# Eight RMS norms of a decoder step: sums of squares with tokens on partitions, and a spread by products with the unit matrix

## Chip, cores and metric

The kernel runs on one core of one Trainium2 chip. The metric is the device time of one execution in microseconds (us); three runs of the kernel before took 1191.6, 1191.7 and 1192.0 us, median 1191.7. A difference of under about 0.2% (2.4 us) cannot be told from no change.

## What is computed

One inference step of a two-layer decoder for 256 prompt tokens and 8 x 8 sample tokens (320 tokens in all, model width 1024) that share all weights. Layer 1 mixes with a complex-diagonal state-space model, layer 2 with sparse attention; each is followed by a gated convolutional MLP. Around every sub-layer stands a norm ahead of it and one behind it:

```python
def rms_norm(x, g):
    x32 = x.astype(jnp.float32)
    y = x32 * lax.rsqrt(jnp.mean(x32 * x32, axis=-1, keepdims=True) + EPS)
    return (y * g.astype(jnp.float32)).astype(x.dtype)

h = modulate(rms_norm(x, p['norm_pre'][layer, 0]), shift, scale)
...
x = x + gate[:, None, :] * rms_norm(out, p['norm_post'][layer, 0])
```

The norm of the shared K/V projection and that of the attention mixer read the same x, so there are eight different row sums, one for each of the norms 0, 1, 2, 3, 4, 6, 7 and 8 of the program; norm 5 uses the result of norm 4.

## The kernel before

Activations lie with features on partitions: x, h and wk are tiles of 128 partitions x 8 tiles k x 320 tokens. The order of work is written out by hand, one program for each engine, with semaphores between them; nothing reorders it later.

One norm r goes through four engines. ScalarE squares the tiles k into h (line 934). TensorE multiplies a 128 x 128 matrix of ones with the squares (lines 515, 560, 562); the sum over the 1024 features of each of the 320 tokens then stands in PSUM bank 7 on all 128 partitions, so that it needs no spreading. ScalarE takes the root of that 128 x 320 tile (line 944, tile rroot), VectorE its reciprocal (line 1451, tile rinv), and VectorE multiplies with rinv.

There are two forms of the sum. Norms 0, 2, 4 and 7 (ahead of a sub-layer) call `sums(r)`: eight products of 320 columns, one as soon as each square is there. Norms 1, 3, 6 and 8 (behind a sub-layer) have most squares added by VectorE first, at the end of `dense`, and take two products. Norms 1 and 2, 3 and 4, 6 and 7 follow one another directly: `added` (VectorE) scales by rinv and adds to x tile by tile, ScalarE squares x behind it, TensorE sums, and then `modulated` (VectorE and ScalarE) makes the input of the next matrix products, first tile first. Those products (`product`, lines 487, 488, 491) wait for it.

TensorE's program around the norms: `modulation(j)` is a set of eight fp32 products (line 504; the profile shows each fp32 product as two instructions, so 16) on one chunk of the modulation weights. At the start stand modulation 0 to 2, sums(0), modulation(3), sixteen transposes of the state-space input matrix (line 599, semaphore `bt_mm`), sixteen products with a single column each (`page_bias`, line 610), and then a loop of 16 units (`inputs_of`, `hidden`, a modulation, `hidden_part`, line 647). In the first two units SyncE loads the pages of the compressed cache (line 435) only after `bt_mm` has come four times, and then, in the same queue, the weights of the next modulations (line 394). Later, modulation(25) stands ahead of norm 1's sum, modulation(26) behind it and ahead of sums(2), and modulation(27) between sums(2) and the first MLP.

Of the kernel before, what the change touches and what calls it, by code (L numbers as in the profile page):

```python
# [16 lines left out]
P = 128  # L17
D, SEQ, DB, DS, PAST, PAGE = 1024, 256, 8, 8, 1024, 128
# [14 lines left out]
NPJ = KVH * 2  # L33
NMOD0 = 4
SPLIT, PIECE = 3, 8
SKEW = 2
RING = 3
SLOT = 4096
# [13 lines left out]
def build_step(nc, dram):  # L52
# [8 lines left out]
    with ctx:  # L61
        sems = {}

        def S(name):
            if name not in sems:
                sems[name] = ctx.enter_context(nc.semaphore(name))
            return sems[name]

        def sb(name, cols, dt=F32, rows=P):
            return ctx.enter_context(nc.sbuf_tensor(name, [rows, cols], dt))  # L70
# [43 lines left out]

        mod = sb("mod", 112 * NB)[:, :].rearrange("p (m b) -> p m b", b=NB)
        silc = sb("silc", KT * 32)[:, :].rearrange("p (k b) -> p k b", b=32)
        rinv = sb("rinv", T)[:, :]
        rroot = sb("rroot", T)[:, :]
        kcT = sb("kcT", NB * 2 * NC)[:, :].rearrange("p (b e n) -> p b e n", b=NB, e=2)
        vc = sb("vc", NB * 256)[:, :].rearrange("p (b n) -> p b n", b=NB)  # L120
        cmp_bias = sb("cmp_bias", 2)[:, :]
# [7 lines left out]

        def bank(i):  # L130
            return PS[:, i, :]

        def table(t, cols):
            out, at = {}, 0
# [341 lines left out]
        def _(pe):  # L476
# [16 lines left out]
            def modulation(j):  # L493

                if j in aside:
                    pe.wait_ge(S(f"aside{j}"), 16)
                    w = aside[j].rearrange("p (k g n) -> p k g n", k=2, g=4)
                else:
                    w = arrived(pe, f"mod{j}").rearrange("p (k g n) -> p k g n", k=2, g=4)
                if j % 4 == 0 and j >= 4:  # L500
                    pe.wait_ge(S("mod_wide"), j // 4)
                for k in range(2):
                    for g in range(4):
                        mm = pe.matmul(PS[32 * g:32 * g + 32, 5, :], silc[:, 2 * (j % 4) + k, :], w[:, k, g, :],  # L504
                                       start=(j % 4 == 0 and k == 0), stop=(j % 4 == 3 and k == 1))
                mm.then_inc(S("mod_mm"), 1)

            def sums(r):

                for k in range(KT):  # L510
                    sum_of(r, k)

            def sum_of(r, k):
                pe.wait_ge(S("sq"), KT * (nth_norm[r] - 1) + k + 1)
                mm = pe.matmul(PS[:, 7, 0:T], C["ones"], h[:, k, :], start=(k == 0), stop=(k == KT - 1))  # L515
                if k == KT - 1:
                    mm.then_inc(S("sum"), 1)

            def h_ready(r):
                pe.wait_ge(S("hp"), KT * nth_mod[r])  # L520
# [2 lines left out]
            def dense(tag, chunks, kt, src, per, banks, ev, ready, norm=None, beside=None, ahead_of_sum=None):  # L523


                m = 0
                if kt == KT:
                    for step in range(KT + 2 * SKEW):
                        for i in range(3):
                            k = step - SKEW * i  # L530
                            if not 0 <= k < KT:
                                continue
                            if i == 0:
                                pe.wait_ge(S(ready[0]), ready[1] + k + 1)
                            mm = product(PS[:, banks[i], 0:T], chunks[0], KT * i + k, src, k, k == 0, k == KT - 1)
                            if k == KT - 1:
                                mm.then_inc(S(f"{tag}_mm"), 1)
                    for i in range(2):
                        if beside is not None:
                            beside(i)  # L540
                for name in chunks:
                    for i in range(per):
                        if kt == KT and m < 3:
                            m += 1
                            continue
                        if m >= len(banks):
                            pe.wait_ge(S(ev), m - len(banks) + 1)
                        for k in range(kt):
                            if m == 0:
                                pe.wait_ge(S(ready[0]), ready[1] + k + 1)  # L550
                            mm = product(PS[:, banks[m % len(banks)], 0:T], name, kt * i + k, src, k, k == 0, k == kt - 1)
                        mm.then_inc(S(f"{tag}_mm"), 1)
                        if beside is not None and m >= 1:
                            beside(m - 1)
                        m += 1
                if ahead_of_sum is not None:
                    modulation(ahead_of_sum)
                if norm is not None:
                    pe.wait_ge(S("sq_added"), (KT - 2) * nth_dense[norm])
                    pe.matmul(PS[:, 7, 0:T], C["ones"], h[:, 0, :], start=True, stop=False)  # L560
                    pe.wait_ge(S("sq"), KT * nth_norm[norm])
                    pe.matmul(PS[:, 7, 0:T], C["ones"], h[:, KT - 1, :], start=False, stop=True).then_inc(S("sum"), 1)

            def split_of(r):
                return "h_lo", KT * (nth_split[r] - 1)
# [27 lines left out]
                modulation(j)  # L593
            sums(0)
            modulation(NMOD0 - 1)
            pe.wait_ge(S("bx_done"), 4)
            for q in range(16):
                e, f = q // 8, q % 8
# [96 lines left out]
            dense("glu", ["glu0", "glu1"], KT, gb, 4, (0, 1, 2, 3), "glu_ev", ("g_lo", 0), norm=1, ahead_of_sum=25)  # L695
            modulation(26)
            sums(2)
            modulation(27)
            ffn(0)


            sums(4)
            dense("kv", ["kv0", "kv1", "kv2"], KT, hb_kv, 4, (0, 1, 2, 3), "kv_ev", split_of(4))

            def rotated(i, src):
# [219 lines left out]
            finished(len(jobs) - 1)  # L925
            dense("o", ["o0", "o1"], KT, ob, 4, (0, 1, 2, 3), "o_ev2", ("o_lo", 0), norm=6)
            sums(7)
            ffn(1)


        @block.scalar
        def _(act):
# [8 lines left out]

            def root(r):
                act.wait_ge(S("sum"), nth_norm[r])
                act.activation(rroot, PS[:, 7, 0:T], ACT.Sqrt, scale=1.0 / D, bias=eps).then_inc(S("root"), 1)

            def modulated(r, tile, dst=None):

# [482 lines left out]
        def _(dve):  # L1430
            chain, posted = [0], {}

            def link(ins):

                chain[0] += 1
                ins.then_inc(S("dve_chain"), 1)
                dve.wait_ge(S("dve_chain"), chain[0])
# [8 lines left out]
            def tt(out, a, b, op):  # L1446
                return dve.tensor_tensor(out, a, b, op)  # L1447

            def inverse(r):
                dve.wait_ge(S("root"), nth_norm[r])  # L1450
                link(dve.reciprocal(rinv, rroot))  # L1451

            def samples(v):
                return v[:, :, SEQ:T].rearrange("p k (b t) -> p k b t", b=DB)
# [4 lines left out]
            def modulated(r, tile, dst):  # L1459


                out = h if r == 0 else wk
                of_samples = [
                    lambda: link(tt(out[:, :, SEQ:T], x[:, :, SEQ:T], rinv[:, SEQ:T].unsqueeze(1).broadcast_to([P, KT, DB * DS]), ALU.mult)),
                    lambda: link(tt(samples(out), samples(out), per_sample(tile + 8), ALU.mult)),
                    lambda: post(tt(samples(out), samples(out), per_sample(tile), ALU.add), "hs"),
                ]
                for k in range(KT + 3):
                    if k < KT:
                        post(tt(out[:, k, 0:SEQ], x[:, k, 0:SEQ], rinv[:, 0:SEQ], ALU.mult), "scaled", own=(k == KT - 1))  # L1470
                    if k < 3:
                        of_samples[k]()
                    elif dst is not None:
                        dve.wait_ge(S("h_hi"), KT * (nth_cast[r] - 1) + k - 2)
                        post(tt(dst[2][:, k - 3, :], wk[:, k - 3, :], dst[0][:, k - 3, :].bitcast(F32), ALU.subtract), "h_lo", own=False)
# [32 lines left out]
            def added(r, tile, i):  # L1508

                dve.wait_ge(S("gate_prompt"), KT * nth_dense[r])  # L1510

                def normed(k):
                    chain[0] += 1
                    tt(wk[:, k, :], wk[:, k, :], rinv, ALU.mult).then_inc(S("dve_chain"), 1)
                    return chain[0]

                ready = normed(0)
                for k in range(KT):
                    following = normed(k + 1) if k + 1 < KT else None
                    dve.wait_ge(S("dve_chain"), ready)  # L1520
                    post(tt(x[:, k, :], x[:, k, :], wk[:, k, :], ALU.add), f"x_done{i}", own=(k == KT - 1))
                    ready = following
# [131 lines left out]
            for e in range(2):  # L1654
                link(tt(p1, h0[:, e], ar, ALU.mult))
                link(tt(p2, h0[:, 1 - e], ai, ALU.mult))
                link(tt(AH[:, e], p1, p2, ALU.subtract if e == 0 else ALU.add))
            post(dve.tensor_copy(rinv[:, 0:1], AH[:, 0, 0, 0:1]), "cx_done")

            dve.wait_ge(S("x_in"), 16)  # L1660
            dve.wait_ge(S("vec_in"), 16)
# [453 lines left out]
```

## Time and profile before

| | us |
|---|---|
| median of three runs | 1191.7 |
| the profiled execution, its own time | 1190.8 |
| its span, first to last instruction | 1189.1 |
| TensorE products busy in it | 1074.2 |
| VectorE busy | 810.7 |
| ScalarE busy | 560.3 |

The profile is that of one execution. PE is TensorE's products, PEld its loads of the stationary operand (they overlap products), DVE is VectorE, ACT ScalarE, POOL GpSimd, SP SyncE and SPq its queue of transfers. L515 is line 515 of the kernel. PEclk or "granted clock" is the share of TensorE's full 2.4 GHz that was granted: 1.00 or, at 1.2 GHz, 0.50. A chain of waits is followed back from the last instruction: at each step to what released it.

### The profile page before, as it was taken

What the parts mean: (1) busy time and instruction counts of PE and PEld (TensorE: products, weight loads), DVE (VectorE), ACT (ScalarE), POOL (GpSimd) and SP (SyncE); (2) the same over time, 40 slices, a digit from 0 to 9 for tenths busy, and PEclk for the clock granted to TensorE, in tenths of its full rate; (3) what the DMA queues carried; (4) which work ended last, traced back from release to release, by engine and by line L of the source; (5) the groups of instructions that cost most, each with busy time, mean ns of one, the idle gap of its engine ahead of it and who ended that gap; (6) DMA issues with size and microseconds to landing.
All of it is one profiled execution on the core that took longest, in us unless ns stands there. A gap on an engine that the chain in (4) does not pass through costs nothing.

```text
span 1189.1 us, 19332 instructions
## 1 busy us (share of the span) xinstructions
PE 1074.2 (90%) x6916; PEld 707.8 (60%) x6916; DVE 810.7 (68%) x1311; ACT 560.3 (47%) x1146; POOL 249.4 (21%) x392
## 2 busy tenths in 40 slices
PE   3789999999979999999879997889989699999995
PEld 0456565665636666666546765546666366666663
DVE  5699895988587777744572567765544777777434
ACT  2421121122556666654462427754445476666542
POOL 1385554560001122100010122013410021111000
PEclk9789989999989999999989997889999799999998
DMA  8667768777733444244602530017882133343441
GB/s 347 242 216 242 279 236 339 276 247 289 328 142 130 154 142 142 99 147 146 239 1 91 204 134 19 1 62 240 273 309 101 63 142 143 142 147 113 144 143 45
DMA packets 52531, 205.04 MB, mean 172 GB/s; under 512 B 7250, under 2 KB 36050, under 8 KB 41810
## 3 DMA queue, kind: packets, MB, share of 16 engines
q1 hardware_dynamic: 49362, 195.40, 45.5%
q0 software_dynamic: 3072, 8.39, 2.3%
q8 instruction: 55, 0.90, 0.3%
q14 instruction: 42, 0.34, 0.1%
HBM read 199.39 MB, written 4.38 MB: 171 GB/s over the span
## 4 chain that ended last, share of the span: by engine, by line
PE 76%; DVE 12%; ACT 4%; DMA 3%; issue 2%; SPq 2%; POOL 1%; DVEq 0%; ACTq 0%; POOLq 0%
PE PS L488 17%; PE PS L487 16%; PE PS L491 15%; PE PS L647 7%; DVE space L1447 4%; PE PS L885 4%; PE PS L504 3%; PE PS L515 2%; PE PS L676 2%; DVE wk_sb L1447 2%; DMA x_sb<-x 2%; DVE rinv L1451 1%; PE PS L817 1%; PE PS L802 1%; PE PS L838 1%
## 5 line engine op out<-in xcount | busy, mean ns | idle before, releaser
L487 PE MATMUL PS<-space_rounded 128*128 128x320 f32 x1344 | 565.8, 421 | 27.3 <-DVE space L1447 20.8
L488 PE MATMUL PS<-space_rounded,lo 128*128 128x320 bf16 x1344 | 427.4, 318 | 0.0
L491 PE MATMUL PS<-space,ring 128*128 128x320 bf16 x1344 | 402.7, 300 | 0.0
L1447 DVE TENSOR_TENSOR lo<-ring,space_rounded 128x1024 bf16<-128x1024 f32 (+1 forms) x172 | 205.7, 1200 | 214.1 <-ACT space_rounded L987 212.4
L487 PEld LDWEIGHTS PS<-space_rounded 128*128 128x128 f32 x1344 | 255.4, 190 | 95.3 <-DVE space L1447 26.7
L987 ACT ACTIVATE space_rounded<-ring 128x1024 fp32r<-128x1024 f32 (+1 forms) x172 | 176.6, 1032 | 222.9 <-PE PS L488 219.9
L488 PEld LDWEIGHTS PS<-space_rounded,lo 128*128 128x128 bf16 x1344 | 129.4, 96 | 125.0 <-issue 3.5
L491 PEld LDWEIGHTS PS<-space,ring 128*128 128x128 bf16 x1344 | 135.5, 101 | 0.0
L647 PE MATMUL PS<-space 128*128 128x256 f32 x512 | 115.6, 384 | 0.0
L647 PEld LDWEIGHTS PS<-space 128*128 128x128 f32 x512 | 96.6, 191 | 28.9 <-issue 16.3
L1550 DVE SCALAR_TENSOR_TENSOR space<-space,vec_sb 128x336 f32<-128x336 f32 x176 | 91.6, 565 | 1.9 <-ACT space L1029 0.6
L504 PE MATMUL PS<-ring,silc 128*32 128x512 f32 x416 | 62.9, 700 | 28.9 <-DMA ring<-w_mod 17.3
L1375 POOL COPY conv_rows<-space 128x4 f32<-128x4 f32 x44 | 30.2, 686 | 275.4 <-ACT space L1021 275.4
L1447 DVE TENSOR_TENSOR space<-space 128x256 f32<-128x256 f32 (+6 forms) x196 | 61.6, 333 | 15.2 <-ACT space L1059 9.5
L1029 ACT ACTIVATE space<-space,vec_sb 128x336 f32<-128x336 f32 x88 | 54.0, 660 | 1.5
L1306 POOL DMA_DIRECT2D ring<-pool_k x32 | 23.1, 722 | 148.4 <-issue 148.4
L504 PEld LDWEIGHTS PS<-ring,silc 128*32 128x32 f32 x416 | 14.4, 120 | 61.0 <-issue 54.0
L1724 DVE TENSOR_TENSOR_SCAN space<-space 128x1280 f32<-128x1280 f32 x16 | 50.0, 3122 | 0.5
L1226 ACT ACTIVATE space<-PS 128x512 f32<-128x512 f32 (+1 forms) x56 | 31.4, 589 | 40.2 <-PE PS L838 20.7
L885 PE MATMUL PS<-ring,space 128*128 128x256 f32 x192 | 46.1, 383 | 2.6 <-ACT space L1226 2.2
L1447 DVE TENSOR_TENSOR space<-PS,consts_sb 128x8 f32<-128x8 f32 (+5 forms) x69 | 27.1, 408 | 30.7 <-PE PS L709 18.0
L1352 POOL TENSOR_TENSOR x_sb<-space 128x512 f32<-128x512 f32 x32 | 43.2, 1349 | 2.5
(220 smaller groups left out, 1374.3 us busy)
## 6 DMA issues: line engine op xcount, KB each, us to landing
ring<-w_mod SPq DMA_DIRECT2D x22, 2048.0 KB, 8.8
ring<-w_up SPq DMA_DIRECT2D x22, 2048.0 KB, 8.0
ring<-w_down SPq DMA_DIRECT2D x16, 1408.0 KB, 6.0
space<-pool_cmp SPq DMA_DIRECT2D x128, 128.0 KB, 2.3
ring<-w_mod_kv SPq DMA_DIRECT2D x4, 2048.0 KB, 10.2
ring<-w_kv SPq DMA_DIRECT2D x3, 2048.0 KB, 8.1
ring<-w_glu SPq DMA_DIRECT2D x2, 2048.0 KB, 8.0
space<-w_mod SPq DMA_DIRECT2D x2, 2048.0 KB, 16.7
```

Of the source, the lines that this page charges most:

```text
L487: pe.matmul(out, wr[:, p % SPLIT, at:at + P], xr[:, k, :], start=start, stop=False)
L488: mm = pe.matmul(out, lo[:, p % SPLIT, at:at + P], xh[:, k, :], start=False, stop=False)
L491: return pe.matmul(out, w, xl[:, k, :], start=False, stop=stop)
L504: mm = pe.matmul(PS[32 * g:32 * g + 32, 5, :], silc[:, 2 * (j % 4) + k, :], w[:, k, g, :], start=(j % 4 == 0 and k == 0), stop=(j % 4 == 3 ...
L647: mm = pe.matmul(PS[:, 6, at:at + 256], w1[:, l, :], pages_of[:, :, l % 8, :], start=(l % 8 == 0), stop=(l % 8 == 7))
L885: mm = pe.matmul(PS[:, 7, 0:256], ops[c][0], ops[c][1], start=(c == 0), stop=(c == len(ops) - 1))
L987: act.activation(wr[:, p % SPLIT, 0:P * tiles], ring[:, n % RING, c:c + P * tiles], ACT.Copy).then_inc(S("hi_ready"), 1)
L1029: act.activation(CV[:, s, a, :], e[:, a, 0:CW], ACT.Identity, bias=conv_b[:, l, m:m + 1], scale=conv_w[:, l, m, 0:1]).then_inc(S(f"conv0_{ ...
L1352: tab(pool.tensor_tensor(tabl[:, s, :, 0:SEQ], pt1.rearrange("p (i t) -> p i t", i=2), pt2.rearrange("p (i t) -> p i t", i=2), op))
L1447: return dve.tensor_tensor(out, a, b, op)
L1550: post(dve.scalar_tensor_tensor(out=CV[:, s, a, :], in0=XE[:, s, a, k:k + CW], scalar=conv_w[:, l, m, k:k + 1], in1=CV[:, s, a, :], op0=AL ...
L1724: post(dve.tensor_tensor_scan(zf, decay, zf, 0.0, ALU.mult, ALU.add), "scanned")
```

## The change

The sum is turned around. The squares of 80 tokens (`TG`) of a tile k become the stationary operand and a single column of ones the moving one, so that four products for each k give the sums of the 320 tokens as a tile of 80 partitions x 4 columns, `row_sums`. Root and reciprocal run on 80 x 4. Then `spread_norm(r)` brings the result back to all partitions: four products, each with one column of `rows_inv` repeated 128 times as the stationary operand and an 80 x 80 unit matrix as the moving one, into PSUM bank 6 (bank 4 for norm 0). VectorE's multiplications read rinv from there instead of from SBUF. VectorE's `inverse` therefore ends with a wait for TensorE (`rinv`), and TensorE has a wait for VectorE (`inverse`). A write of one column into rinv that had only carried a semaphore (line 1658) is gone.

```diff
+            def tile_sums(k, start, stop):
+
+                for g in range(4):
+                    mm = pe.matmul(row_sums[:, g:g + 1], h[:, k, TG * g:TG * g + TG], C["ones"][:, 0:1],
+                                   start=(start and g == 0), stop=(stop and g == 3))
+                if stop:
                     mm.then_inc(S("sum"), 1)
+
+            def spread_norm(r):
+
+                pe.wait_ge(S("inverse"), nth_norm[r])
+                out = rinv_of(r)
+                for g in range(4):
+                    mm = pe.matmul(out[:, TG * g:TG * g + TG], rows_inv[:, g:g + 1].broadcast_to([TG, P]), ident[0:TG, 0:TG],
+                                   start=True, stop=True)
+                mm.then_inc(S("rinv"), 1)
...
                     pe.wait_ge(S("sq_added"), (KT - 2) * nth_dense[norm])
-                    pe.matmul(PS[:, 7, 0:T], C["ones"], h[:, 0, :], start=True, stop=False)
+                    tile_sums(0, True, False)
                     pe.wait_ge(S("sq"), KT * nth_norm[norm])
-                    pe.matmul(PS[:, 7, 0:T], C["ones"], h[:, KT - 1, :], start=False, stop=True).then_inc(S("sum"), 1)
+                    tile_sums(KT - 1, False, True)
+                    spread_norm(norm)
...
             modulation(NMOD0 - 1)
+            spread_norm(0)
             pe.wait_ge(S("bx_done"), 4)
...
             modulation(26)
             sums(2)
+            spread_norm(2)
             modulation(27)
             ffn(0)
...
-                act.activation(rroot, PS[:, 7, 0:T], ACT.Sqrt, scale=1.0 / D, bias=eps).then_inc(S("root"), 1)
+                act.activation(rows_root, row_sums, ACT.Sqrt, scale=1.0 / D, bias=eps[0:TG, :]).then_inc(S("root"), 1)
...
-                link(dve.reciprocal(rinv, rroot))
+                post(dve.reciprocal(rows_inv, rows_root), "inverse", own=False)
+                dve.wait_ge(S("rinv"), nth_norm[r])
```

Behind sums(4) and sums(7) a spread is put in the same way. TensorE's order at the start of the program, before:

```order
L504 MATMUL PS<-ring,silc 32x512 x24
L515 MATMUL PS<-space,consts_sb 128x320 x8
L504 MATMUL PS<-ring,silc 32x512 x8
L599 MATMUL PS<-consts_sb,space 128x128 x16
L610 MATMUL PS<-vec_sb,space 128x1 x16
```

and now (line numbers are those of the changed file):

```order
L510 MATMUL PS<-ring,silc 32x512 x24
L526 MATMUL PS<-consts_sb,space 80x1 x32
L510 MATMUL PS<-ring,silc 32x512 x8
L536 MATMUL PS<-consts_sb,rows_inv 128x80 x4
L622 MATMUL PS<-consts_sb,space 128x128 x16
L633 MATMUL PS<-vec_sb,space 128x1 x16
```

The eight sums have become 32, and the spread stands between modulation(3) and the transposes. TensorE's order around norms 1 and 2, with modulation 25, 26 and 27, before:

```order
L504 MATMUL PS<-space,silc 32x512 x8
L560 MATMUL PS<-space,consts_sb 128x320
L562 MATMUL PS<-space,consts_sb 128x320
L504 MATMUL PS<-space,silc 32x512 x8
L515 MATMUL PS<-space,consts_sb 128x320 x8
L504 MATMUL PS<-ring,silc 32x512 x8
L487 MATMUL PS<-space_rounded 128x320
```

and now:

```order
L510 MATMUL PS<-space,silc 32x512 x8
L526 MATMUL PS<-consts_sb,space 80x1 x8
L536 MATMUL PS<-consts_sb,rows_inv 128x80 x4
L510 MATMUL PS<-space,silc 32x512 x8
L526 MATMUL PS<-consts_sb,space 80x1 x32
L536 MATMUL PS<-consts_sb,rows_inv 128x80 x4
L510 MATMUL PS<-ring,silc 32x512 x8
L493 MATMUL PS<-space_rounded 128x320
```

A spread now stands ahead of modulation(26) and another ahead of modulation(27).

## Rows read from the trace of the kernel before

**Rows 1.** The page: shares of the span in the chain that ended last, by engine.

```profile
PE 76%; DVE 12%; ACT 4%; DMA 3%; issue 2%; SPq 2%; POOL 1%; DVEq 0%; ACTq 0%; POOLq 0%
```

**Rows 2.** Chain of waits around norms 1 and 2: start, length (us), what.

```profile
331.74 0.82 PE PS L562 x2
332.59 0.54 ACT rroot L944
333.22 2.16 DVE rinv L1451
...
337.25 6.18 PE PS L515 x16
...
344.02 2.16 DVE rinv L1451
...
350.50 0.63 PE PS L487
```

**Rows 3.** Single lines: count, shortest/median/longest in ns, first and last start, shapes.

```profile
L1451 DVE RECIPROCAL rinv<-rroot x8: 2152/2153/2155, 39.4 to 1177.7; 128x320 f32<-128x320 f32 x8
...
L1622 DVE RECIPROCAL space<-space x1: 353/353/353, 25.3 to 25.3; 128x32 f32<-128x32 f32 x1
...
L1144 ACT ACTIVATE warm<-eps x1: 203/203/203, 331.1 to 331.1; 128x1 f32<-128x1 f32 x1
...
L610 PEld LDWEIGHTS PS<-vec_sb,space x64: 186/192/333, 42.2 to 175.8; 128*128 128x128 f32 x64
...
L676 PEld LDWEIGHTS PS<-space x128: 106/110/110, 81.0 to 286.4; 128*32 128x32 f32 x128
```

**Rows 4.** Timeline, line 610 at both its places: start, length of all, engine, line, count.

```profile
42.21 3.65 PEld L610 LDWEIGHTS PS<-vec_sb,space 128*128 128x128 f32 x32
...
169.53 6.67 PE L610 MATMUL PS<-vec_sb,space 128*128 128x1 f32 x32 [1.50 <-DVE space L1447]
```

**Rows 5.** Stretches: start:end, length, PE, PEld, DVE, ACT, POOL busy (count), PEclk, DMA share, GB/s.

```profile
42.20:45.95 3.75, 3.75 (x35) 3.66 (x33) 3.58 (x9) 1.07 (x3) 0.00 (x0) 1.00 0.23 63
...
169.90:176.20 6.30, 6.30 (x30) 6.21 (x30) 6.16 (x6) 0.00 (x0) 5.09 (x6) 0.50 0.61 156
...
337.25:340.50 3.25, 3.25 (x6) 2.14 (x7) 3.25 (x9) 1.88 (x4) 0.00 (x0) 0.50 0.02 5
340.60:343.40 2.80, 2.80 (x15) 1.64 (x16) 2.55 (x5) 1.34 (x3) 1.27 (x4) 1.00 0.02 6
...
350.50:354.10 3.60, 3.60 (x13) 2.23 (x13) 3.26 (x8) 3.60 (x10) 0.00 (x0) 0.50 0.41 173
```

**Rows 6.** Timeline at the start, TensorE and SyncE's queue.

```profile
31.67 7.06 PE L515 MATMUL PS<-space,consts_sb 128*128 128x320 f32 x16 [5.86 <-ACT space L934]
38.66 1.92 PE L504 MATMUL PS<-ring,silc 128*32 128x512 f32 x16
40.52 1.97 PE L599 MATMUL PS<-consts_sb,space 128*128 128x128 f32 x16
...
43.54 17.31 SPq L435 DMA_DIRECT2D space<-pool_cmp  x16
60.89 0.43 SPq L394 DMA_DIRECT2D ring<-w_mod  x1
...
69.27 3.64 PE L504 MATMUL PS<-ring,silc 128*32 128x512 f32 x16 [3.77 <-DVE space L1447]
```

**Rows 7.** Transfers issued from 30 to 110 us: count, KB each, median us to landing.

```profile
ring<-w_mod SPq DMA_DIRECT2D x4, 2048.0 KB, 8.0
```

**Rows 8.** Timeline, one of the squares of norm 2 and the sums of norm 4.

```profile
338.34 0.47 ACT L934 ACTIVATE space<-x_sb 128x320 f32<-128x320 f32 x1 [0.33 <-DVE x_sb L1447]
...
591.62 6.98 PE L515 MATMUL PS<-space,consts_sb 128*128 128x320 f32 x16 [4.70 <-ACT space L934]
```

**Rows 9.** Groups of VectorE instructions by shape: count, busy us, mean ns, idle before.

```profile
L1447 DVE TENSOR_TENSOR space<-space 128x320 f32<-128x320 f32 x36 | 17.7, 490 | 0.5
...
L1447 DVE TENSOR_TENSOR space<-PS,consts_sb 128x320 f32<-128x320 f32 x12 | 5.9, 490 | 18.2 <-PE PS L709 18.0
```

More of the change, by code:

```diff
@@ L35 @@
 SPLIT, PIECE = 3, 8
+TG = T // 4
 SKEW = 2
@@ L116, in build_step @@
         silc = sb("silc", KT * 32)[:, :].rearrange("p (k b) -> p k b", b=32)
-        rinv = sb("rinv", T)[:, :]
-        rroot = sb("rroot", T)[:, :]
+        rows_inv = sb("rows_inv", 4)[0:TG, :]
+        rows_root = sb("rows_root", 4)[0:TG, :]
         kcT = sb("kcT", NB * 2 * NC)[:, :].rearrange("p (b e n) -> p b e n", b=NB, e=2)
@@ L131, in bank, with rinv_of @@
             return PS[:, i, :]
+        row_sums = PS[0:TG, 7, 0:4]
+        def rinv_of(r):
+            return PS[:, 4 if r == 0 else 6, 0:T]
         def table(t, cols):
@@ L514, in sum_of @@
                 pe.wait_ge(S("sq"), KT * (nth_norm[r] - 1) + k + 1)
-                mm = pe.matmul(PS[:, 7, 0:T], C["ones"], h[:, k, :], start=(k == 0), stop=(k == KT - 1))
-                if k == KT - 1:
-                    mm.then_inc(S("sum"), 1)
+                tile_sums(k, k == 0, k == KT - 1)
+            def tile_sums(k, start, stop):
[3 more added lines that the diff above has]
+                if stop:
+                    mm.then_inc(S("sum"), 1)
+            def spread_norm(r):
[5 more added lines that the diff above has]
+                mm.then_inc(S("rinv"), 1)
             def h_ready(r):
@@ L702, in _ @@
             sums(4)
+            spread_norm(4)
             dense("kv", ["kv0", "kv1", "kv2"], KT, hb_kv, 4, (0, 1, 2, 3), "kv_ev", split_of(4))
@@ L927, in _ @@
             sums(7)
+            spread_norm(7)
             ffn(1)
@@ L1462, in modulated @@
                 out = h if r == 0 else wk
+                rinv = rinv_of(4 if r == 5 else r)
                 of_samples = [
@@ L1510, in added @@
                 dve.wait_ge(S("gate_prompt"), KT * nth_dense[r])
+                rinv = rinv_of(r)
                 def normed(k):
@@ L1656, in _ @@
                 link(tt(p2, h0[:, 1 - e], ai, ALU.mult))
-                link(tt(AH[:, e], p1, p2, ALU.subtract if e == 0 else ALU.add))
-            post(dve.tensor_copy(rinv[:, 0:1], AH[:, 0, 0, 0:1]), "cx_done")
+                ins = tt(AH[:, e], p1, p2, ALU.subtract if e == 0 else ALU.add)
+                if e == 0:
+                    link(ins)
+                else:
+                    post(ins, "cx_done")
             dve.wait_ge(S("x_in"), 16)
```

## The prediction

> **What bounds the kernel now.** I read the chain of waits first: three quarters of the span on it are TensorE's [rows 1], and between its long stretches of products stand the norms. Norms 1 and 2 show the pattern: last products of the sum at 331.74, root, reciprocal of 2.16 us (to 335.38), scaling and squares, the sums from 337.25 to 343.43, root and reciprocal again (to 346.18), and, after the scaling of the next input, the first product of the MLP at 350.50 [rows 2]. Nothing covers this; whatever the eight norms lose or gain moves the end. The eight reciprocals take 2.15 us each [rows 3], 17 us in all: that is what the change is after. Then I looked at what the replacement costs, which line 610 shows: it too multiplies a stationary 128 x 128 fp32 operand with one moving column. And I looked at the granted clock beside it, since the sums come after TensorE has been idle.
>
> **The price of a sum.** Each new product is two instructions, as each fp32 product is, and each needs its own load of the stationary operand. At line 610 the load sets the pace: 32 of them take 3.65 us, 0.114 each, at the first place, where the clock is 1.00, and 6.67 us, 0.208 each, at the second [rows 4], where it is 0.50 [rows 5]. A load of 128 columns lasts 192 ns and one of 32 columns 110 [rows 3], 0.85 ns a column, so I scale the pace with the columns: 80 of 128 give 0.071 us at the full clock and 0.130 at the half, an estimate from these rows. Ends: 0.05 if more than the columns shrank, 0.208 if none does.
>
> A `sums(r)` thus becomes 64 loads instead of 16 instructions of 320 columns: 4.6 us at the full clock, 8.3 at the half, with 0.3 for the end of the last product. Before it takes 6.2 to 7.1 [rows 2, 6, 8]. Squares arrive every 0.80 us (0.47 of work and 0.33 of waiting for x) [rows 8] and would cover 0.57 a tile, but not 1.04. So the clock decides. In the old sums of norm 2 the clock stood at 0.50 to 340.5 and at 1.00 from 340.6 [rows 5]: it came up while they ran. At line 610's second place TensorE did nothing but one-column products back to back from 169.9 to 176.2, and the clock stayed at 0.50 throughout [rows 5]. The new sums have that form, and all but those of norm 2 start after TensorE idled for microseconds. I price them at 0.50 to their end.
>
> The Trainium skill speaks against this: TensorE: Matmul & The Clock Gate, section LDWEIGHTS (loading the stationary operand), gives a load the time columns/1.2 ns, whatever the clock; that is 107 ns for 128 columns and 67 for 80. By it 64 loads take 4.3 us. The trace has 114 at the full clock and 208 at the half [rows 4, 5], so I follow the trace and keep the page's outcome as a rival.
>
> **A single norm, from the last square to the scaled result.** Before (norm 1): 331.74 to 335.4, 3.7 us [rows 2]. After: eight loads 0.57 and 0.2 for the end of the product; the root of four columns, about 0.20 as for one column [rows 3], with 0.05 of hand-over; a reciprocal of four columns, by the line through 353 ns for 32 and 2153 for 320 [rows 3] some 0.18, with 0.1; then the new pass over TensorE, eight loads of 128 columns at 0.114 and 0.25 for the end, 1.16, with 0.05 on either side. Sum 2.6: a gain of 1.1 at the full clock. At the half clock the loads cost 1.04 and 1.67 and the sum is 4.0: a loss of 0.3.
>
> VectorE now reads rinv from PSUM. I put that at nothing: 320 columns take 490 ns with and without a PSUM operand [rows 9].
>
> **Norm 0, at the start.** The old sums run from 31.67 to 38.73 and modulation(3) behind them to 40.58 [rows 6]. The new ones: 8.3 + 0.3, to 40.3. Modulation(3) starts behind them at the half clock, 3.64 us, as at 69.27 [rows 6], to 43.9. Then comes the spread (0.9 to 1.7 and 0.1), and only then the sixteen transposes: 1.97 us [rows 6] at the full clock, some 3.4 at the half. They end at 46.8 to 49.1 instead of 42.5, +4.3 to +6.6. Behind `bt_mm` SyncE waits with the sixteen page loads (43.54 to 60.85) and the weights queued after them (60.89) [rows 6], which land 8.0 us later [rows 7], at 68.9, just as the product that needs them starts (69.27) [rows 6]. So the delay passes into the loop undiminished. VectorE's own path (norm 0's spread stands behind modulation(3) on TensorE, and VectorE waits for it ahead of its first modulation) is late by 3.4 to 4.2 and lies inside that. I take +5.0. The reciprocal saved here buys nothing, since modulation(3) was late anyway.
>
> **Norms 1 and 2.** Norm 1 gains 1.1: scaled from 334.3. But modulation(26), which used to run beneath root and reciprocal, is queued behind the spread and ahead of sums(2): 1.9 us at the full clock, to 336.2, just as the first square is there (336.1); at the half clock to 338. Sums(2) at the half clock: to 344.9. Root and reciprocal 0.55, spread 2.1: 347.6 instead of 346.2, +1.4. If the clock holds for half of the sums, -0.2; if modulation(26) runs at the half as well, +3.2. Modulation(27), moved behind the spread, takes 3.64 at most and hides beneath the 4.3 us from 346.2 to 350.5. It may help: it keeps TensorE at work until just before the MLP, whose first 3.6 us run at 0.50 now [rows 5]; at most 1.8 can come back, I take 0.7. Net +0.7, ends -1.8 and +4.
>
> **Norms 3 and 4, 6 and 7, 8.** Norm 3: -1.1, so sums(4) start at 590.5 instead of 591.62 [rows 8] and end, at the half clock, at 599.1 instead of 598.6; root, reciprocal 0.55 and a spread of 2.1 instead of 2.8: +0.5. Norms 6 and 7 are the same pattern a layer later: +0.6. Norm 8 stands alone behind long products at the full clock: -1.1.
>
> Sum: 5.0 + 0.7 + 0.5 + 0.6 - 1.1 = +5.7 us. The profiled execution takes 1190.8 and would take 1196.5; the median lies 0.9 above it, at 1191.7, so 1197.4.
>
> **Rivals.** (a) Faster: the clock comes up during the one-column sums, or the loads don't depend on it. Then a tile costs 0.57, beneath the squares' 0.8; seven norms gain 1.1 each, and norm 0 only pays the spread ahead of the transposes, +1.1: -6.6, 1185.1. It decides from a load of 80 columns at 0.1 us or less. For it: the old sums do bring the clock up. Against: the 6.3 us at 0.50 [rows 5]. By the section named above this is what comes. (b) The change does less harm because the start has slack: if the loop waits for other transfers, the 5.0 shrinks to 0 or 1, and 1191.7 + 0.7 to 1.7 is about 1193. For it: transfers are in the chain at the start. Against: they are issued one after another behind `bt_mm`, so they shift too. (c) Dearer still: modulation(26) and the transposes all at the half clock, 6.6 at norm 0 and 4 at norms 1 and 2: +10.6, 1202.3. (d) PSUM operands cost VectorE time. The Trainium skill, Perfetto Trace Analysis, section Optimizing Scalar/DVE Operations, gives VectorE about 60 ns of access on SBUF and 125 on PSUM for each instruction; with 65 ns more for eight multiplications at norm 8 and four on each path to a first product, an estimate of 1.3 us. From rows alone the price is 0 [rows 9], and a tenth of an instruction, 0.05, on the same twenty would give +1.0: 1198.4.
>
> **Chances.** The forecast (+2.5 to +9) 0.52, (a) 0.17, (b) 0.14, (c) 0.12, (d) 0.05. A measurement tells about 0.2%, 2.4 us. Slower by more: forecast, (c), (d), 0.69; within: (b), 0.14; faster: (a), 0.17. The range, 1188 to 1203, takes in (b), (c), (d) and both ends of norm 0 and of norms 1 and 2, and leaves most of (a) out.
>
> **What would show it.** In the changed profile: 64 loads of 80 columns in 8.3 us in each `sums(r)` with the clock at 0.50 (wrong if they take under 5); the reciprocal under 0.2 us; the spread 1.1 to 2; norm 0's transposes ending 4 to 7 us later and the loop's second modulation (69.27) as late; norm 8 shorter by 1.1. A clock of 1.00 during the sums, or a second modulation that is not later, makes the forecast wrong.

## The result, and the profile after

The changed kernel took 1195.2 us (median of ten runs, 1193.1 to 1202.2), the kernel before beside it 1191.4 (ten runs, 1189.2 to 1192.1). The ratio of the two sets of runs is 1.0041, 95% interval 1.0027 to 1.0054: by it 4.9 us slower (3.2 to 6.4), while the medians lie 3.8 us apart. The forecast was 1197.4, 5.7 above the kernel before, with a range of 1188 to 1203, and slower at 0.69.

The profiled execution of after took 1193.1 us, the fastest of its ten, that of before 1190.8. So the two traces differ by only 2.3 us; they show where the time goes, and the ratio how much it is.

First the page of after: busy time, then the chain's shares by engine, then the group of the new sums (line 526; busy, mean ns, idle before).

```profile
PE 1093.7 (92%) x7220; PEld 735.9 (62%) x7220; DVE 793.9 (67%) x1310; ACT 558.2 (47%) x1146; POOL 248.7 (21%) x392
...
PE 77%; DVE 9%; DMA 4%; SPq 4%; ACT 4%; issue 2%; DVEq 0%; POOL 0%; ACTq 0%; POOLq 0%
...
L526 PE MATMUL PS<-consts_sb,space 128*80 128x1 f32 x320 | 37.7, 251 | 11.7 <-ACT space L960 11.0
```

VectorE's share of the chain fell from 12% [rows 1] to 9%: the reciprocals are gone, as intended. TensorE's rose to 77% and SyncE's queue from 2 to 4%. That is the exchange: time of VectorE against time of TensorE and, at the start, of the queue behind it.

The timeline of the start in after (TensorE, then SyncE's queue, then TensorE in the loop), and the granted clock (PEclk, third number from the end) in stretches of it:

```profile
31.69 8.70 PE L526 MATMUL PS<-consts_sb,space 128*80 128x1 f32 x64 [5.85 <-ACT space L960]
40.31 3.52 PE L510 MATMUL PS<-ring,silc 128*32 128x512 f32 x16
43.76 1.12 PE L536 MATMUL PS<-consts_sb,rows_inv 80*128 80x80 f32 x8
44.71 1.91 PE L622 MATMUL PS<-consts_sb,space 128*128 128x128 f32 x16
...
47.69 17.34 SPq L441 DMA_DIRECT2D space<-pool_cmp  x16
65.07 0.43 SPq L400 DMA_DIRECT2D ring<-w_mod  x1
...
73.26 3.64 PE L510 MATMUL PS<-ring,silc 128*32 128x512 f32 x16 [3.94 <-DMA ring<-w_mod]
...
31.70:40.20 8.50, 8.50 (x64) 8.50 (x64) 6.30 (x13) 3.73 (x8) 0.00 (x0) 0.50 1.01 422
40.40:43.50 3.10, 3.10 (x16) 0.50 (x16) 0.17 (x1) 0.26 (x1) 0.00 (x0) 0.50 0.65 275
43.70:46.40 2.70, 2.70 (x28) 2.64 (x25) 1.38 (x4) 1.65 (x4) 0.00 (x0) 1.00 0.01 3
```

Against [rows 6]: the sums take 8.70 instead of 7.06 us, modulation(3) at the half clock 3.52 instead of 1.92, the spread stands behind it, the transposes begin at 44.71 instead of 40.52. Page loads (43.54 before) and weights (60.89) come 4.15 and 4.18 later, and so does the loop's second modulation (69.27), which now waits for those weights.

Norms 1 and 2 in after, the same two views; [rows 2, 5] answer to them:

```profile
335.99 1.12 PE L536 MATMUL PS<-consts_sb,rows_inv 80*128 80x80 f32 x8 [0.63 <-DVE rows_inv L1477]
337.04 3.62 PE L510 MATMUL PS<-space,silc 128*32 128x512 f32 x16
340.59 5.83 PE L526 MATMUL PS<-consts_sb,space 128*80 128x1 f32 x64
346.98 2.00 PE L536 MATMUL PS<-consts_sb,rows_inv 80*128 80x80 f32 x8 [0.56 <-DVE rows_inv L1477]
...
337.20:340.40 3.20, 3.20 (x16) 0.44 (x10) 3.20 (x9) 1.27 (x3) 0.00 (x0) 0.50 0.19 82
340.60:343.80 3.20, 3.20 (x49) 3.20 (x45) 3.17 (x9) 1.94 (x5) 0.10 (x4) 1.00 0.00 0
344.00:346.20 2.20, 2.20 (x19) 2.20 (x18) 0.89 (x1) 0.14 (x1) 0.96 (x1) 0.50 0.04 11
```

The sums of norm 2 follow modulation(26) without a gap. They begin at the full clock (49 of the instructions within 3.2 us) and the rest runs at the half, though TensorE never pauses.

The shift between the traces (start of an instruction in after, less its start in before) makes the ledger: +4.1 at the loop's first modulation, +3.7 at 126 us, +2.4 from 129 on, +2.9 entering norm 1. Then norms 1 and 2 give -1.15 and +1.34, norms 3 and 4 -1.15 and +1.48, attention -0.3, norms 6 and 7 -1.15 and +1.53, norm 8 -1.15: +2.35 at the end.

The step of 1.3 at 126 to 129 us is one modulation of the loop, before and after, each with the granted clock in it:

```profile
126.16 3.25 PE L504 MATMUL PS<-ring,silc 128*32 128x512 f32 x16 [2.03 <-DVE space L1447]
...
126.20:129.30 3.10, 3.10 (x16) 0.61 (x16) 3.03 (x3) 0.31 (x1) 3.04 (x4) 0.57 0.95 358
```

```profile
129.87 1.92 PE L510 MATMUL PS<-ring,silc 128*32 128x512 f32 x16 [2.01 <-DVE space L1473]
...
129.90:131.70 1.80, 1.80 (x16) 0.43 (x16) 1.76 (x2) 0.31 (x1) 1.74 (x3) 1.00 1.02 432
```

It ran mostly at the half clock in before (0.57) and at the full in after. So this is no slack in the loop, but the clock standing elsewhere when that modulation came. The step back from +2.4 to +2.9, at 303 us, is of the same kind: from 303.1 to 306.3 the granted clock was 1.00 in before and 0.50 in after.

### The profile page after: what moved, and what is told of

The parts are those of the page before. It is cut to its first block, busy times and chain, and to the rows that moved or that the text cites. A ratio compares the mean times of both kernels' runs of the same rounds, so it can differ in the third digit from the quotient of the medians.

```text
span 1191.4 us, 19939 instructions
## 1 busy us (share of the span) xinstructions
PE 1093.7 (92%) x7220; PEld 735.9 (62%) x7220; DVE 793.9 (67%) x1310; ACT 558.2 (47%) x1146; POOL 248.7 (21%) x392
## 4 chain that ended last, share of the span: by engine, by line
PE 77%; DVE 9%; DMA 4%; SPq 4%; ACT 4%; issue 2%; DVEq 0%; POOL 0%; ACTq 0%; POOLq 0%
PE PS L494 17%; PE PS L493 16%; PE PS L497 15%; PE PS L670 7%; PE PS L510 3%; DVE space L1473 3%; PE PS L910 3%; PE PS L526 3%; PE PS L699 2%; DMA x_sb<-x 2%; DVE wk_sb L1473 2%; SPq L389 2%; DMA ring<-w_mod 1%; PE PS L827 1%; PE PS L863 1%
## 5 line engine op out<-in xcount | busy, mean ns | idle before, releaser
L526 PE MATMUL PS<-consts_sb,space 128*80 128x1 f32 x320 | 37.7, 251 | 11.7 <-ACT space L960 11.0
```

Of the source, the lines that this page charges most:

```text
L526: mm = pe.matmul(row_sums[:, g:g + 1], h[:, k, TG * g:TG * g + TG], C["ones"][:, 0:1], start=(start and g == 0), stop=(stop and g == 3))
```

## The experiments

Times are medians; the ratio is to the kernel before, run beside each. It is not the ratio of the medians: for e2_norm0_new the medians lie 3.7 us apart, and the ratio says 6.4.

| kernel | what | us | ratio, 95% |
|---|---|---|---|
| e1_norm0_old | new form but at norm 0 | 1190.0 | 0.9995 (0.9981 to 1.0008) |
| e2_norm0_new | new form at norm 0 alone | 1195.2 | 1.0054 (1.0033 to 1.0075) |
| e3_short_new | at norms 1, 3, 6, 8 alone | 1190.0 | 0.9989 (0.9976 to 1.0002) |
| e4_long_new | at norms 2, 4, 7 alone | 1197.4 | 1.0059 (1.0045 to 1.0073) |
| f4_transposes_first | transposes ahead of modulation(3) | 1195.6 | 1.0051 (1.0031 to 1.0072) |
| f1_start_filler | 20 constant products ahead of sums(0) | 1198.4 | 1.0065 (1.0050 to 1.0081) |
| f2_all_filler | constant products in all gaps | 1215.8 | 1.0207 (1.0191 to 1.0222) |
| h1_start_filler10 | ten ahead of sums(0) | 1192.0 | 1.0021 (1.0004 to 1.0038) |
| k2_start_filler10_again | the same once more | 1191.0 | 0.9997 (0.9979 to 1.0016) |
| h2_all_filler_sized | fillers in all gaps, half as many | 1197.0 | 1.0080 (1.0044 to 1.0115) |
| f3_short_mod26 | e3, modulation(26) moved | 1188.8 | 0.9985 (0.9969 to 1.0002) |
| k1_short_kept | f3 and one filler at each short norm | 1187.8 | 0.9969 (0.9953 to 0.9986) |

### Which norms pay: one part at a time

Both forms stand in one file, and a tuple says which norms take the new one.

```diff
+NEW = (1, 2, 3, 4, 6, 7, 8)
...
-            def tile_sums(k, start, stop):
+            def tile_sums(k, start, stop, r):
+                if r not in NEW:
+                    mm = pe.matmul(PS[:, 7, 0:T], C["ones"], h[:, k, :], start=start, stop=stop)
+                    if stop:
+                        mm.then_inc(S("sum"), 1)
+                    return
```

> Norm 0 in the old form, the other seven in the new one. Theory S (the start pays): norm 0 costs 2.4 to 4.1 us, and the other seven come out even, four short norms (1, 3, 6, 8) at -1.15 each and three long ones (2, 4, 7) at +1.35 to +1.55: -0.2 us against the kernel before, about 1191.2. Theory P (the pairs of norms pay, and the start is absorbed in the loop behind it): still +3 to +4, about 1195.

```diff
+NEW = (0,)
```

> Only norm 0 in the new form. Theory S: its 64 loads at half clock, modulation(3) at half clock behind them and the spread ahead of the transposes make the loop start 4 us late, of which up to 1.7 comes back: +2.4 to +4.1, 1193.8 to 1195.5. Theory P: within 1 us of the kernel before, 1191 to 1192.5.

The start alone costs 6.4 us by the ratio (3.9 to 8.9), 3.7 between the medians and 4.4 in the profiled execution, which took the median, 1195.2. Without it the other seven norms come out even (-0.6). That is as the forecast's terms have it (+5.0 and +0.7), and against the rival by which the start has slack.

```diff
+NEW = (1, 3, 6, 8)
```

> Norms 1, 3, 6 and 8 in the new form (two sums of eight loads each), norms 0, 2, 4 and 7 in the old one. Theory S: each of the four gains 1.15, -4.6 us, about 1186.8. Rival (what a short norm gains is lost again behind it, since the long sum only starts earlier at half clock, or waits for modulation(26), which now runs behind the spread): only norm 8 keeps its gain, -1 to -2, about 1190.

```diff
+NEW = (2, 4, 7)
```

> Norms 2, 4 and 7 in the new form (64 loads each), the others in the old one. Theory S: each costs 1.35 to 1.55 us, +4.3, about 1195.7. Rival (the loads hide beneath the squares as they would at full clock): -1.1 each, about 1188.

The signs came as the theory has them, the sizes did not: -1.3 instead of -4.6, and +7.0 instead of +4.3. For e3_short_new the time is that of its rival (about 1190), and its interval does not tell it from no change; the rival for e4_long_new (1188) is out. Norms 1 and 2 of e3_short_new show one thing that the rival says, that the long sum waits for modulation(26):

```profile
336.14 3.64 PE L516 MATMUL PS<-space,silc 128*32 128x512 f32 x16
339.71 5.48 PE L531 MATMUL PS<-space,consts_sb 128*128 128x320 f32 x16
```

Norm 1's sums begin 1.5 us later here than in before (332.16 against 330.62), and those of norm 2 begin 2.5 later (339.71 against 337.25 [rows 2]): norm 1's gain does not reach them, though they then take 5.48 instead of 6.18.

And the two don't add up to e1: together they make +5.7, there -0.6. Two places in the traces account for some 3 to 3.6 of these 6.3 us.

The first is a single norm whose clock falls midway. Norm 6 of e3_short_new, timeline and stretches:

```profile
920.95 0.73 PE L537 MATMUL PS<-consts_sb,space 128*80 128x1 f32 x8 [0.46 <-ACT space L973]
922.31 2.00 PE L549 MATMUL PS<-consts_sb,rows_inv 80*128 80x80 f32 x8 [0.63 <-DVE rows_inv L1496]
...
920.00:921.90 1.90, 1.23 (x15) 1.05 (x14) 0.69 (x1) 1.55 (x5) 0.00 (x0) 0.99 0.74 138
922.00:926.00 4.00, 2.00 (x8) 1.78 (x8) 1.83 (x6) 1.26 (x2) 0.00 (x0) 0.50 0.92 389
```

The sums run at the full clock and the spread at the half: 2.00 us instead of 1.12, and the norm gains 0.28 instead of 1.15. Norm 8 of the same execution shows the same. In after both had the full clock.

The second is what stands ahead of the sums of norm 2. In e4_long_new norm 1 is the old one, modulation(26) runs beneath its reciprocal, and TensorE is idle for 2.85 us before the sums:

```profile
337.50 8.69 PE L537 MATMUL PS<-consts_sb,space 128*80 128x1 f32 x64 [2.85 <-ACT space L973]
...
337.60:346.00 8.40, 8.40 (x64) 8.40 (x64) 5.79 (x13) 3.23 (x7) 1.27 (x4) 0.50 0.01 3
```

They run at 0.50 from end to end, 8.69 us against 5.83 in after, where modulation(26) led into them; norm 2 costs 2.6 us there by the MLP's start and 3.2 by its end, and 1.3 in after. So the new norm 1 helps the new norm 2 by keeping TensorE at work ahead of it, and the price of the parts depends on each other.

### Does the start's delay go through the transposes?

```diff
             sums(0)
-            modulation(NMOD0 - 1)
-            spread_norm(0)
             pe.wait_ge(S("bx_done"), 4)
...
                 if q % 4 == 3:
                     mm.then_inc(S("bt_mm"), 1)
+            modulation(NMOD0 - 1)
+            spread_norm(0)
```

> The changed kernel (1195.2) with the sixteen transposes put ahead of modulation(3) and of norm 0's spread, instead of behind them. Theory S (the sums' delay reaches the loop through the transposes, for which SyncE's page loads and the weights behind them wait): they end at about 43.8 instead of 46.6, page loads and weights move up by 2.8, the loop with them: 1192.4. Rival V (VectorE's path to the first modulated input carries it: modulation(3) and the spread now end some 2 to 3.4 us later): 1195 to 1198.

The timeline, TensorE and SyncE's queue:

```profile
40.30 3.65 PE L620 MATMUL PS<-consts_sb,space 128*128 128x128 f32 x16
43.89 2.31 PE L510 MATMUL PS<-ring,silc 128*32 128x512 f32 x16
...
54.70 3.64 PE L510 MATMUL PS<-ring,silc 128*32 128x512 f32 x16 [0.32 <-issue]
...
62.87 0.43 SPq L400 DMA_DIRECT2D ring<-w_mod  x1
...
74.86 3.64 PE L510 MATMUL PS<-ring,silc 128*32 128x512 f32 x16 [7.51 <-DVE space L1473]
```

Both theories are half right; the time is that of theory V. The loads move up by 2.2 to 2.7 us and the loop's first modulation with them (54.70 instead of 57.45). But the second modulation waits no longer for the weights; it waits for VectorE, whose first scaling is 2.4 us later, and starts at 74.86 instead of 73.26. The total does not change (1195.6). The delay of the sums reaches the loop by two paths, and in after VectorE is done for this modulation at 72.4, only 0.9 us before it starts behind the weights (73.26): relieving one path gains nothing.

### Does the clock set the price?

Constant products keep TensorE at work ahead of the sums of norm 0. They compute nothing that is used.

```diff
+            def filler(n, bank):
+                for _ in range(n):
+                    pe.matmul(PS[:, bank, 0:T], ident, C["cos"], start=True, stop=True)
...
             for j in range(NMOD0 - 1):
                 modulation(j)
+            pe.wait_ge(S("params_in"), 64)
+            filler(20, 6)
             sums(0)
```

> The changed kernel (1195.2) with twenty products of 320 fp32 columns on constants, into a PSUM bank that nothing reads there, ahead of the sums of norm 0: TensorE, idle there for 5.9 us (25.8 to 31.7), works at 1.00 until just before them. Theory C (the granted clock sets the price of the one-column products): the clock is still 1.00 when the sums begin, they end at 35 to 38 instead of 40.4, and the transposes, SyncE's page loads and the loop come 2.5 to 5 us earlier: 1190 to 1193. Rival L (a load takes what it takes in these sums, whatever the clock): the 64 loads still take 8.3 us or more, 1195 to 1196.

I had taken one of a product's two instructions for the product, so the filler was twice too long and the time fell behind both forecasts. The trace, of the fastest of its six executions (1195.4), still tells something. Timeline and stretches:

```profile
25.88 11.03 PE L615 MATMUL PS<-consts_sb 128*128 128x320 f32 x40
36.75 6.58 PE L526 MATMUL PS<-consts_sb,space 128*80 128x1 f32 x64
...
36.80:39.40 2.60, 2.60 (x37) 2.60 (x36) 1.61 (x4) 0.00 (x0) 0.00 (x0) 0.94 1.05 441
40.20:43.20 3.00, 3.00 (x24) 3.00 (x23) 0.00 (x0) 0.00 (x0) 0.00 (x0) 0.50 0.75 317
```

The sums start at the full clock behind 11 us of wide products, with no gap, all squares ready. 37 instructions take 2.6 us; then the clock falls and 24 take 3.0. TensorE was busy throughout: here one-column products, back to back, did not hold the clock.

With ten products:

```diff
-            filler(20, 6)
+            filler(10, 6)
```

> f1_start_filler with ten products in place of twenty. There a product took 0.55 us (two instructions), not the 0.27 assumed, so that twenty ran 5.1 us past the first square; ten end at about 31.4, just ahead of it. Theory C (the clock sets the price of the one-column products): the sums begin at 1.00 at 31.7 and end at 35 to 38 instead of 40.4; transposes, page loads and the loop come 2.5 to 4.5 us earlier than in the changed kernel (1195.2): 1190.5 to 1193. Rival D (something else delays the start: the page loads wait for another event, or the loop for VectorE): 1194.5 to 1196.

The median fell by some 3 us to 1192.0, where the clock theory has it and below rival D's 1194.5, but the interval still overlaps the changed kernel's. The profiled execution was the slowest of the six (1198.4): in it the sums began at 1.00 at 32.95 but ran at 0.50 from about 35 us on, and took 6.65. So I ran it again.

> h1_start_filler10 once more, word for word, for a profile of one of its usual executions: there the profiled one, 1198.4, was the slowest of six, and in it the clock stood at 0.50 when the filler began. Theory C (the clock sets the price): a profile at about 1192 shows the clock at 1.00 when the sums begin, sums that end by 38, and a second modulation of the loop 2.5 to 4.5 us earlier than the changed kernel's (73.26). Rival D (the 3 us came from elsewhere): the second modulation at 73 as before.

1191.0, with an interval (0.9979 to 1.0016) that lies apart from the changed kernel's (1.0027 to 1.0054): the filler does bring time back. A profile at 1191.3:

```profile
32.90 4.68 PE L526 MATMUL PS<-consts_sb,space 128*80 128x1 f32 x64
37.51 2.85 PE L510 MATMUL PS<-ring,silc 128*32 128x512 f32 x16
40.29 2.00 PE L536 MATMUL PS<-consts_sb,rows_inv 80*128 80x80 f32 x8
42.08 3.43 PE L628 MATMUL PS<-consts_sb,space 128*128 128x128 f32 x16
...
33.10:37.50 4.40, 4.40 (x63) 4.39 (x62) 4.08 (x10) 2.34 (x4) 0.00 (x0) 1.00 0.96 398
```

The same 64 instructions take 4.68 us at 1.00 where they took 8.70 at 0.50. Each costs 0.072 here (4.61 us from 32.90 to 37.51, over 64) and 0.133 in after (the 64 within 8.50 us of its first stretch). Busy transfers do not explain it: the DMA engines were busy for 0.96 of the time here, and for 0.01 of it at norm 2 of e4_long_new, where the sums took 8.69. Then the clock falls, and modulation(3), spread and transposes pay for it (3.43 instead of 1.91), so that the second modulation moves up by only 1.3 us in this trace (71.97). The expectation of 2.5 to 4.5 was met by the sums, which end 2.8 earlier, and missed by the loop; nor did the second modulation stay at 73, as rival D has it. Between the medians the gain is 3 to 4 us; the traces (1191.3 against 1193.1) show about half of it, as they do for after itself.

The Trainium skill, TensorE: Matmul & The Clock Gate, section LDWEIGHTS (loading the stationary operand), gives columns/1.2 ns without regard to the clock, by estimate 67 ns for 80 columns. As the pace of these instructions, each with its load, the trace agrees with that at 1.00 (72 ns). At 0.50 it does not (133), and there the measurement decides.

### Fillers everywhere

The kernel of f1_start_filler, with constant products in the other gaps too; norms 2 and 7 get the same as norm 4, but for the seven ahead of the sums, which norm 2 does not get.

```diff
                 for k in range(KT):
                     sum_of(r, k)
+                    if k < KT - 1:
+                        filler(1 if r == 0 else 2, 6 if r == 0 else 4)
...
+                    filler(2, 4)
                     spread_norm(norm)
...
+            filler(7, 4)
             sums(4)
+            filler(2, 4)
             spread_norm(4)
```

> The kernel of f1_start_filler with constant products in the other gaps too: one between the tiles of the sums of norm 0, two between those of norms 2, 4 and 7, seven ahead of the sums of norms 4 and 7, two ahead of every spread of norms 1 to 8. Theory C: with the clock at 1.00 the tiles cost 0.3 us of loads and hide beneath the squares' 0.8, every norm gains about 1.1 as norm 8 does in the changed kernel, and the start is back at its old time or earlier: 1181 to 1187, faster than both kernels. Rival L: the filler only adds to the sums, 1196 to 1205. Between (the clock falls in some of the gaps all the same): 1187 to 1193.

Then with fewer; ahead of sums(0) stand ten instead of twenty, ahead of each spread one instead of two.

```diff
-                    if k < KT - 1:
-                        filler(1 if r == 0 else 2, 6 if r == 0 else 4)
+                    if k < KT - 1 and (r > 0 or k % 2):
+                        filler(1, 6 if r == 0 else 4)
...
-            filler(7, 4)
+            filler(3, 4)
```

> f2_all_filler with the filler sized by the 0.55 us of a product, so that it fits into the gaps: ten ahead of the sums of norm 0 and one after every second tile in them, one after every tile of norms 2, 4 and 7 (0.27 + 0.55 against a square every 0.80), three ahead of the sums of norms 4 and 7, one ahead of every spread of norms 1 to 8. Theory C: with the clock at 1.00 the sums end with the last square, so that norms 1, 3, 6, 8 gain 1.1 each, norms 2, 4 and 7 about 1 each and the start stands within 1 of the old kernel: 1181 to 1186, faster than both kernels. Rival F (the clock falls in the gaps that are left, or the filler itself holds up sums and spreads): 1190 to 1197.

The first, with the filler twice too long as in f1_start_filler, took 1215.8, more than each of its forecasts. The second took 1197.0, at the upper end of rival F's range (by the ratio 9.5 us above the kernel before). In h2_all_filler_sized two tiles of norm 2's sums and the clock in them:

```profile
341.64 0.67 PE L532 MATMUL PS<-consts_sb,space 128*80 128x1 f32 x8
342.18 0.78 PE L516 MATMUL PS<-consts_sb 128*128 128x320 f32 x2
342.80 0.67 PE L532 MATMUL PS<-consts_sb,space 128*80 128x1 f32 x8
...
341.00:349.70 8.70, 8.70 (x75) 6.97 (x74) 3.93 (x9) 2.33 (x6) 1.27 (x4) 1.00 0.01 3
```

The clock stays at 1.00 and a tile's eight instructions take 0.54 us (341.64 to 342.18). But the filler behind them takes 0.62 up to the next tile, and a tile 1.16, against a square every 0.80. The cover eats what the clock gives back. Both expectations had priced a tile's own instructions at about 0.3 us, half of what the prediction had (0.57) and the trace shows. Here holding the clock by useless work paid only where TensorE was idle anyway, ahead of sums(0).

### What the single norms are worth by themselves

```diff
-            modulation(26)
             sums(2)
             spread_norm(2)
+            modulation(26)
             modulation(27)
```

> The new form at the four single norms (1, 3, 6, 8) alone, as in e3_short_new (1190.0, where 1186.8 had been hoped for), with modulation(26) moved behind the sums of norm 2, so that it no longer stands between norm 1's spread and these sums. Theory M (modulation(26), 3.6 us at the half clock, holds the sums of norm 2 back by more than norm 1 gained): 1.5 us come back, 1188.5. Rival P (the gain depends on whether the clock fell within the single norms, as at norms 6 and 8 of e3_short_new, and modulation(26) costs nothing): 1190 as before.

1188.8 against 1190.0 for e3_short_new, with intervals that overlap: the time does not tell theory M from rival P. The trace, of the second slowest of its twelve executions (1194.1), shows that M was too simple:

```profile
333.31 1.12 PE L549 MATMUL PS<-consts_sb,rows_inv 80*128 80x80 f32 x8 [0.63 <-DVE rows_inv L1496]
336.31 7.08 PE L531 MATMUL PS<-space,consts_sb 128*128 128x320 f32 x16 [1.88 <-ACT space L973]
```

Norm 1 gained its 1.15, the old sums of norm 2 begin that much earlier, and take 7.08 instead of 6.18 us [rows 2], since more of them lie ahead of the clock's rise (granted from 340.6 to 343.8: 0.87, and 1.00 in before). Part of a single norm's gain is given back by the long norm behind it, in the old form too.

```diff
                     tile_sums(KT - 1, False, True, norm)
+                    pe.matmul(PS[:, 4, 0:T], ident, C["cos"], start=True, stop=True)
                     spread_norm(norm)
```

> f3_short_mod26 (the new form at norms 1, 3, 6 and 8 alone, modulation(26) behind the sums of norm 2; 1188.8) with one constant product of 320 columns, 0.55 us at 1.00, in the 0.63 us that TensorE idles between the sums and the spread of each of the four norms. Theory K (the clock falls in these norms in some executions, as at norms 6 and 8 in e3_short_new, and the product keeps it at 1.00): every one of the four gains its 1.1, and what norms 2, 4 and 7 give back stays under half of it: 1186 to 1188, faster than both kernels. Rival G (the clock falls ahead of that gap, or the sums of the long norms behind give the gain back): 1188.5 to 1190, no difference to f3_short_mod26.

Norm 8 in its trace:

```profile
1173.59 0.73 PE L537 MATMUL PS<-consts_sb,space 128*80 128x1 f32 x8 [0.52 <-ACT space L974]
1174.18 0.78 PE L597 MATMUL PS<-consts_sb 128*128 128x320 f32 x2
1174.94 1.12 PE L549 MATMUL PS<-consts_sb,rows_inv 80*128 80x80 f32 x8
```

This version as a whole is faster than both kernels: 1187.8, ratio 0.9969 (0.9953 to 0.9986), below the kernel before by 3.7 us by the ratio and 3.0 between the medians, and 7.4 below the changed one's median. The time is that of theory K. The product fits into the idle time, and three of the four spreads took 1.12 us, the fourth 1.35. In the trace each of the four single norms gains 1.1 to 1.2, but norms 2 and 7 give back 0.7 and 1.1 of it; norm 4, whose sums took 6.14 us instead of 6.98 [rows 8], adds to it.

That the filler makes the difference to f3_short_mod26 isn't shown, since the intervals overlap. Nor is it shown that the new form at the four single norms beats the kernel before without the filler: the intervals of e3_short_new and f3_short_mod26 reach to 1.0002.

One thing in this trace warns against reading small differences from two single executions. Norm 0 has its old form in both kernels, and yet norm 1's sums begin 2.2 us earlier here than in before (first before, then here):

```profile
330.62 0.81 PE L560 MATMUL PS<-space,consts_sb 128*128 128x320 f32 x2 [0.41 <-DVE space L1447]
```

```profile
328.42 0.73 PE L537 MATMUL PS<-consts_sb,space 128*80 128x1 f32 x8 [0.71 <-DVE space L1490]
```

The sums of norm 0 took 7.06 us in before [rows 6] and 5.99 here: the clock was at 0.50 up to 36.7 there, and at 1.00 from 34.6 on here.

## Why the prediction was right, step by step

| step | predicted | found |
|---|---|---|
| one instruction of 80 columns, clock 1.00 / 0.50 | 0.071 / 0.130 | 0.072 / 0.133 |
| sums(0) | 8.6, at 0.50 throughout | 8.70, at 0.50 throughout |
| spread, 1.00 / 0.50 | 1.16 / 2.1 | 1.12 / 2.00 |
| a single norm at 1.00 | -1.1 | -1.15, four times |
| a single norm at 0.50 | +0.3 | -0.28 where only the spread had 0.50 |
| norm 0 | +5.0 | +4.1 in the loop, +2.9 at norm 1; alone 6.4 by the ratio, 3.7 between the medians |
| norms 1 and 2 | +0.7 | +0.2 |
| norms 3 and 4; 6 and 7 | +0.5; +0.6 | +0.3; +0.4 |
| norm 8 | -1.1 | -1.15 |
| sum | +5.7 | +2.3 between the traces, +3.8 between the medians, +4.9 by the ratio |

**The price.** Scaling line 610's pace with the columns gave both prices within 3%, and the choice of the lower clock for sums that follow an idle TensorE held at norms 0, 4 and 7. Rival (a) has its condition wrong: the clock did not come up during one-column products: at norms 0, 4 and 7 it stayed at 0.50 for 8.7 us of them, and it even fell during them (f1_start_filler, and norm 2 in after). Two sums of the text are slightly off: a single norm at the half clock comes to 3.8 by its own terms (2.6, and 0.47 and 0.76 more for the loads), not 4.0; norms 3 and 4 come to +0.4 (the sums end 0.5 later, and behind them stand 2.65 instead of 2.8), not +0.5.

**Norm 0.** The chain is the one foretold: sums, modulation(3), spread, transposes, page loads, weights, loop. The transposes had the full clock, so the delay lay just under the lower end, +4.1 against 4.3 to 6.6. That VectorE's path "lies inside that" is right, but closely: f4_transposes_first moved the wait onto it. Rival (b), slack at the start, is out by e2_norm0_new. Of rival (c) one half came: modulation(26) ran at the half clock, the transposes did not.

**Norms 1 and 2.** Two assumptions failed and nearly cancelled; that the result lies near is luck. The sums were priced at 0.50 to their end; modulation(26) ahead of them gave most of them 1.00, and they took 5.83 instead of 8.6. And modulation(26) itself ran at 0.50, 3.62 us, which the text had kept as an end of its range. Up to the MLP's first product (350.50 before, 353.29 after) the two norms come to -0.1 instead of +1.4. The 0.7 from modulation(27) did not come: the MLP's first products still ran at 0.50, up to 357.6, and that cost 0.3 more.

**PSUM.** Rival (d) is out: VectorE's multiplication of 320 columns with rinv in PSUM takes 481 ns; the same multiplication took 486 with rinv in SBUF. The Trainium skill, Perfetto Trace Analysis, section Optimizing Scalar/DVE Operations, has about 60 and 125 ns of access for the two memories; no such difference shows here.

```profile
L1447 DVE TENSOR_TENSOR wk_sb<-wk_sb,rinv 128x320 f32<-128x320 f32 x32 | 15.2, 486 | 0.1
...
L1473 DVE TENSOR_TENSOR wk_sb<-wk_sb,PS 128x320 f32<-128x320 f32 x32 | 15.1, 481 | 4.8 <-PE PS L536 4.8
```

**What stays open.** The traces of after and before differ by 2.3 us, the medians by 3.8, the ratio says 4.9, and the profiled execution of after was the fastest of its ten. Which stage takes the other 1.5 to 2.6 us in the usual execution no trace here shows, so the terms found in the traces do not add up to the 4.9, and its nearness to 5.7 is in part luck. That single modulations and spreads fall on either clock from one kernel's execution to another's (126 us; norm 6), and that an unchanged start differs by 2.2 us between two traces (k1_short_kept), makes it plausible that it is the same thing, but that is argued, not shown.

## What to carry to other kernels

Turning a reduction around so that the reciprocal runs on four columns takes 2 us from VectorE at each norm, but hands TensorE many loads for one-column products, whose price nearly doubles with a halved clock (0.072 and 0.133 us here): price them at the clock that they will run at, which is read from what TensorE did just before, and which can fall while they run (f1_start_filler). Use the form where the sums are short and follow long products (here norms 1, 3, 6 and 8, two tiles each; the gain is clear of the noise only with the filler of k1_short_kept) and keep the old one where they follow idleness or stand ahead of a queue of loads. Before relieving one late path, look for the second that is late by nearly as much.

## What the runs showed that I had not expected

- TensorE kept busy by one-column products alone, without a gap and right behind 11 us of wide ones, lost the full clock (0.94 from 36.8 to 39.4, 0.50 from 40.2 in f1_start_filler); the wide fp32 products between the tiles of h2_all_filler_sized kept it at 1.00.
- Parts of one change do not add: new single norms alone -1.3 us, new long norms alone +7.0, both together -0.6. In part this is because the first decide at which clock the second begin, as at norm 2.
